# Rows of the Toeplitz matrix by (channel, time), with the lag kernel stored in eight shifted copies

## The diff under test

The rows of the (time, channel) partitions are now (channel, time). `w_src` is laid out with time innermost in memory, while the loops of VectorE's instructions still run with the channel innermost; the transposes read it as `(h t)`, contiguous as before. The lag kernel is stored in eight shifted copies, one for each time, on ScalarE's queue behind one more evacuation; the Toeplitz matrix is then loaded by four DMAs over all 128 partitions, in place of eight over 16. `u_scratch` is read by one DMA in place of eight.

```diff
-        w_src = [ca_region[:, at:at + 4096].rearrange("p (r q t h) -> p r q t h", r=2, q=PAIRS, t=T) for at in (0, 5120)]
+        w_src = [ca_region[:, at:at + 4096].rearrange("p (r q h t) -> p r q t h", r=2, q=PAIRS, t=T) for at in (0, 5120)]
...
-        m_toep = m_region.rearrange("p (g m) -> p g m", g=G)
+        m_toep = m_region.rearrange("p (g m n) -> p g m n", g=P // H, m=KS)
+        m_groups = m_region.rearrange("p (g n) -> p g n", g=P // H)
...
-        k_dram = nc.dram_tensor("k_scratch", [KS, P, LAGS * H], F32)
+        k_dram = nc.dram_tensor("k_scratch", [P, T, KS, P], F32)
...
             sp.wait_ge(s_u_out, 16 * KS)
-            for tau in range(T):
-                sp.dma_start(u_chunk[tau * H:(tau + 1) * H, :, :],
-                             u_dram[:, :, tau, :].rearrange("m (g h) c -> h (m g) c", h=H)).then_inc(s_uchunk, 16)
+            sp.dma_start(u_chunk, u_dram[:].rearrange("m (g h) t c -> (h t) (m g) c", h=H)).then_inc(s_uchunk, 16)
...
-            pool.wait_ge(s_k_out, 16)
-            for tau in range(T):
-                pool.dma_start(m_toep[tau * H:(tau + 1) * H, :, :],
-                               k_dram[:, :, (T - 1 - tau) * H:(2 * T - 1 - tau) * H].rearrange("m (g h) n -> h (m g) n", h=H)).then_inc(s_m, 16)
+            pool.wait_ge(s_k_out, 16 * T)
+            k_groups = k_dram[:].rearrange("(g h) t m n -> (h t) g (m n)", h=H)
+            for part in range(M_PARTS):
+                pool.dma_start(m_groups[:, 2 * part:2 * part + 2, :], k_groups[:, 2 * part:2 * part + 2, :]).then_inc(s_m, 16)
             pool.wait_ge(s_e_ps, 8)
-            pool.wait_ge(s_m, 16 * T)
+            pool.wait_ge(s_m, 16 * M_PARTS)
...
-                                      w_src[d][:, r, q0 + q].rearrange("p t h -> p (t h)"), ident[:, :])
+                                      w_src[d][:, r, q0 + q].rearrange("p t h -> p (h t)"), ident[:, :])
...
-            act.dma_start(k_dram[:].rearrange("m p n -> p m n"), k_sb[:, :].rearrange("p (m n) -> p m n", m=KS)).then_inc(s_k_out, 16)
-
             chunk_inputs_copied(6)
+            k_lags = k_sb[:, :].rearrange("p (m n) -> p m n", m=KS)
+            for tau in range(T):
+                act.dma_start(k_dram[:, tau, :, :], k_lags[:, :, (T - 1 - tau) * H:(2 * T - 1 - tau) * H]).then_inc(s_k_out, 16)
```

More of the change, by code:

```diff
@@ L56 @@
 S5_TILES = 7
+M_PARTS = 4
 BLK = 8
@@ L578, in _ @@
             gate_unit(0)
-            pe.wait_ge(s_uchunk, 16 * T)
+            pe.wait_ge(s_uchunk, 16)
             pe.wait_ge(s_z, 2)
@@ L627, in _ @@
             pe.wait_ge(s_ev, 4)
-            pe.wait_ge(s_m, 16 * T)
+            pe.wait_ge(s_m, 16 * M_PARTS)
             for g2 in range(2):
@@ L633, in _ @@
                         g = m * (P // H) + 2 * j + g2
-                        mx = pe.matmul(bank[g2][m * CH:(m + 1) * CH, j * P:(j + 1) * P], u_chunk[:, g, CH:2 * CH], m_toep[:, g, :],
+                        mx = pe.matmul(bank[g2][m * CH:(m + 1) * CH, j * P:(j + 1) * P], u_chunk[:, g, CH:2 * CH], m_toep[:, 2 * j + g2, m, :],
                                   start=(j == 0), stop=False, skip_group_check=True)
```

## The computation

```
def s5_mixer(u, u_ctx, a_re, a_im, log_step, b_re, b_im, c_re, c_im, d_skip, w_glu, b_glu, with_ctx_out):
    y = u * d_skip
    for direction in range(2):
        ab, bb = s5_discretize(a[direction], log_step[direction], b[direction])
        hc = s5_scan(orient(u_ctx), ab, bb)                 # h[t] = ab * h[t-1] + bb @ u[t]
        h  = s5_scan(orient(u), ab, bb, s0=hc[:, -1])
        y  = y + orient(s5_readout(h, c[direction]))        # Re(C h)
    return s5_glu(y, w_glu, b_glu)

x = x + ga1 * merge_branches(s5, sgu, gate_logits, ...)     # modulated, gated, projected
x = x + ga2 * conv_ffn(modulate(rms_norm(x)), w_up, conv_w, conv_b, w_down)
out = rms_norm(x, g_final)
```

## Where the time went without the edit

| | |
|---|---|
| time, median of 3 runs | 464.09 us (463.8 to 465.14) |
| profiled execution, its own time | 465.78 us |
| its span in the profile | 463.8 us |
| TensorE matmul busy | 449.5 us, 97% of the span |
| VectorE busy | 406.5 us, 88% |
| ScalarE busy | 116.8 us, 25% |
| mean granted clock of TensorE | 0.995 |
| DMA | 98.47 MB, 24604 packets, 7608 of them under 512 B |
| chain that ended last | PE 60%, DVE 31%, DMA 7% |

### Its profile

How to read it: one execution, slowest core, us unless ns; L and a number is a source line. 1 busy time by engine, 2 the same in 40 slices (tenths; PEclk the granted TensorE clock), 3 DMA queues, 4 the chain that set the end, 5 groups by cost and what they waited for, 6 DMA issues and landing times.

```text
span 463.8 us, 7680 instructions
## 1 busy us (share of the span) xinstructions
PE 449.5 (97%) x2637; PEld 346.5 (75%) x2637; DVE 406.5 (88%) x817; ACT 116.8 (25%) x216; POOL 45.3 (10%) x73
## 2 busy tenths in 40 slices
PE   8999999989999997999999999999999999999995
PEld 5777857878888886885478888888888887444454
DVE  4599999999999867969836999999999999899974
ACT  5423355135104023201152222122122122200002
POOL 2001100002104222000000111011011011000000
PEclk9999999999999998999999999999999999999999
DMA  8994499743999999989069554564554354400002
GB/s 299 418 421 159 142 335 102 284 160 72 107 219 416 412 395 400 415 348 392 1 256 407 200 185 152 208 226 165 197 204 154 141 181 66 162 0 0 1 0 90
DMA packets 24604, 98.47 MB, mean 212 GB/s; under 512 B 7608, under 2 KB 9280, under 8 KB 16128
## 3 DMA queue, kind: packets, MB, share of 16 engines
q1 hardware_dynamic: 14592, 72.34, 44.5%
q0 software_dynamic: 5056, 18.61, 12.9%
q10 hardware_dynamic: 4928, 7.14, 4.2%
HBM read 95.49 MB, written 2.60 MB: 211 GB/s over the span
## 4 chain that ended last, share of the span: by engine, by line
PE 60%; DVE 31%; DMA 7%; issue 1%; ACT 1%; SPq 0%; DVEq 0%; ACTq 0%
PE bank L756 33%; DVE s_region L1052 13%; PE bank L767 12%; PE bank L667 5%; PE bank L711 5%; DVE z_region L1052 4%; DMA s_region<-mod_w 3%; DVE s_region L1171 2%; DMA s_region<-up_w 2%; PE bank L688 2%; DMA ctx_region<-ctx_t 2%; DVE merge_tmp L1052 1%; DVE s_region L1309 1%; DVE s_region L1421 1%; DVE h_all L1225 1%
## 5 line engine op out<-in xcount | busy, mean ns | idle before, releaser
L756 PE MATMUL bank<-h_all,s_region 128*128 128x256 f32 x704 | 152.3, 379 | 0.2 <-ACT h_all L966 0.2
L756 PEld LDWEIGHTS bank<-h_all,s_region 128*128 128x128 f32 x704 | 133.2, 190 | 19.1 <-ACT h_all L966 0.6
L1571 DVE SCALAR_TENSOR_TENSOR ctx_region<-ctx_region,pk_sb 128x189 f32<-128x189 f32 (+2 forms) x352 | 130.1, 441 | 0.3 <-DVE ctx_region L1571 0.2
L573 PE MATMUL bank<-h_all,ring_region 128*128 128x256 f32 x256 | 56.2, 380 | 0.1
L573 PEld LDWEIGHTS bank<-h_all,ring_region 128*128 128x128 f32 x256 | 48.4, 190 | 7.2 <-issue 0.4
L767 PE MATMUL bank<-s_region,ring_region 128*128 128x512 f32 (+1 forms) x132 | 47.9, 522 | 0.7 <-DMA s_region<-up_w 0.7
L767 PEld LDWEIGHTS bank<-s_region,ring_region 128*128 128x128 f32 x132 | 25.0, 190 | 23.2 <-issue 20.6
L984 ACT ACTIVATE ctx_region<-bank 128x512 f32<-128x512 f32 x22 | 13.1, 597 | 113.3 <-PE bank L756 60.1
L1052 DVE TENSOR_TENSOR s_region<-s_region,power 128x2048 f32<-128x2048 f32 (+1 forms) x16 | 38.1, 2419 | 0.2
L396 POOL TENSOR_TENSOR ring_region<-gates,ctx_region 128x256 f32 x22 | 17.3, 784 | 178.2 <-ACT gates L992 178.2
L482 PE MATMUL bank<-h_all,ring_region 128*128 128x256 f32 x128 | 31.1, 389 | 0.2 <-ACT h_all L829 0.2
(11 more groups left out here) (242 smaller groups left out, 538.1 us busy)
## 6 DMA issues: line engine op xcount, KB each, us to landing
s_region<-up_w SPq DMA_DIRECT2D x33, 1024.0 KB, 4.9
ring_region<-ring_w SPq DMA_DIRECT2D x20, 1024.0 KB, 9.3
s_region<-mod_w POOLq DMA_DIRECT2D x20, 512.0 KB, 15.3
s_region<-early_w SPq DMA_DIRECT2D x4, 1024.0 KB, 21.8
s_region<-out_w SPq DMA_DIRECT2D x4, 1024.0 KB, 13.0
gates<-mod_w ACTq DMA_DIRECT2D x8, 512.0 KB, 5.4
gates<-early_w SPq DMA_DIRECT2D x2, 1024.0 KB, 10.7
s_region<-k_scratch POOLq DMA_DIRECT2D x8, 256.0 KB, 12.0
```

What stands on the lines that cost most here:

```text
L573: mx = pe.matmul(bank[5 - j % 2][:, mm * TOK:(mm + 1) * TOK], ring[:, u % RING, (mm * KD + k) * P:(mm * KD + k + 1) * P], h_x[:, k, :], st ...
L756: mx = pe.matmul(bank[s % 3][:, half * TOK:(half + 1) * TOK], up_ring[:, s, (half * KD + k) * P:(half * KD + k + 1) * P], h2[:, k, :], sta ...
L1571: dve.scalar_tensor_tensor(out=o, in0=a, scalar=cw[:, tile[half], (dy + 1) * 3 + dx + 1], in1=o, op0=ALU.mult, op1=ALU.add).then_inc(s_con ...
```

## Timing with the edit

Slower: a run takes 2.1% more time than it did.

| | before | after |
|---|---|---|
| time, median | 464.42 us (463.8 to 466.61, 5 runs) | 473.27 us (473.15 to 477.61, 5 runs) |
| ratio to before, 95% interval | | 1.0209 (1.0168 to 1.0251) |
| span of the profiled execution | 463.8 us | 471.4 us |
| VectorE busy | 406.5 us | 418.1 us |
| DMA | 98.47 MB, 24604 packets | 100.08 MB, 25053 packets |

The change made the kernel slower, by 8.9 us between the medians and 7.6 us between the two profiled spans. The two differ because the profiled execution of the kernel before was one of its longer ones (465.78 us, 1.4 above the median of 464.42), while that of the kernel after lay at its median (473.23 us).

The account below looks back on a forecast made before the run. VectorE was taken to bound the kernel up to 112 us, then TensorE, continuous but for one 2.48 us gap. 464.1 + 11.5 (strided steps) - 2.5 (gap) = 473.1; forecast 473 us, range 467 to 479.

Parts of the forecast that it names:

- VectorE sets the pace up to 112 us, without slack: Up to 112 us VectorE runs with 0.1 us idle between operations; its last evacuations release TensorE's gate matmuls at 112.23.
- The step costs 0.7 ns an element, 11.5 us: Before 112 us, eight VectorE operations of 2048 elements with 32-byte steps each pay 0.7 ns more an element, 11.5 us total.
- ScalarE's 1.0 ns an element: ScalarE's strided-output gelu takes 2058 ns for 1024 elements, contiguous SiLU 1058; by this figure VectorE's eight operations cost 16.4 us.
- The matrix's way can give back only TensorE's one gap, 2.5 us: At 179.57 us TensorE waits 2.48 us for the S5 gelu behind VectorE's modulation sums; at most this gap goes.
- the clock behind it: After TensorE's gap at 179.57 us, perhaps 1 us of clock could also go; not in the sum.
- 473 us: Forecast time of the whole kernel, from a sum of 473.1 us; chance of being slower 0.86.
- The wider load frees the modulation loads 5 to 8 us earlier, in spite of the larger store: GpSimd waits for the Toeplitz matrix to 138.8 us; the wider load should free its modulation loads some 5 to 8 us earlier.
- The single read of u gives nothing: One read of u in place of eight gains nothing, as u is needed only long after it lands.

## Review

### Why the prediction held, and which of its steps did not

The main cause of the measured outcome, 473.27 us against 464.42, is the time-innermost layout of the sources of `w_in_s5`. VectorE's loops still ran over the channel, so four products wrote, and four sums read and wrote, with a step of 32 bytes. The sums went from 2287 to 3878 ns and the mean of all eight products from 2286 to 3094, together 12.8 us. With this layout alone put into the kernel before it took 477.18 us against 464.22. With it alone taken out of the kernel after, that took 461.37. The rest of the change gave back about 4 us by the medians.

- *VectorE sets the pace up to 112 us, without slack.* Right. The gate matmuls that its evacuations release moved from 112.23 to 125.14 us, 12.91 for 12.8 us of longer operations. Inside that stage TensorE now stood idle for 2.7 and 3.5 us more and ran partly at a lower clock (0.91 granted from 75 to 95 us), which cost nothing, as VectorE was last.
- *The step costs 0.7 ns an element, 11.5 us.* Right mechanism, 1.3 us too small: the sums of this kernel show (3878 - 2287) / 2048 = 0.78 ns. The figure was taken from an operation of 448 elements with wide steps, 949 ns, less about 620 ns for 448 contiguous ones; in plain proportion to 512 in 692 ns these take 605, which would have given 0.77. ScalarE's 1.0 ns an element was no measure for VectorE. By the Trainium skill ("SBUF — State Buffer", the note on SBUF cachelines in "Door 1: The DMA port swizzle") SBUF is accessed in lines of 16 bytes and each access to a new line pays. The trace agrees at 32 bytes. The same note puts the free step for fp32 at 4 elements; measured by itself, 2 elements were free and 4 cost the full 1.5 us an operation, and the measurement decides.
- *The matrix's way can give back only TensorE's one gap, 2.5 us.* The wait was the right one, the amount too small. The gap closed (2.79 us between starts in the two profiles), and the clock behind it gave 1.75 more (32 matmuls in 7.07 instead of 8.83 us, mean granted clock of the stretch 1.00 instead of 0.85), which the prediction named as perhaps 1 us and left out of its sum. The two profiles differ by 0.73 us more late in the kernel, in a stretch of the down projection that took between 19.07 and 19.80 us over all kernels run, 19.80 and 19.29 in two that load the matrix the same way; it can't be booked to the change. (The gap was not the only one either: TensorE also stood idle for 0.67 us at 160 us and 0.56 us at 235 us, and for much the same in the kernel after.) The medians show less than these profiles, as the profiled execution of the kernel before was 1.4 us over its median: about 4 us (477.18 us with the layout alone, 473.27 with the whole change).
- *473 us.* The cost was put some 1.4 us too low and what comes back, by the medians, some 1.6 us too low. The two errors cancel. That the forecast lies within 0.3 us of the measured time is luck; that the kernel is slower by some 9 us, and for this cause, is not.
- *The wider load frees the modulation loads 5 to 8 us earlier, in spite of the larger store.* Right for this kernel: measured from the start of the gate matmuls, GpSimd was released at 18.7 us instead of 26.6. From the first load to the release it took 11.7 us instead of 25.8, and from the store to the first load 9.9 instead of 4.0. What the prediction did not see is that neither the copies nor the wide load was needed. With the single store and the eight loads put back, only to partitions eight apart, GpSimd was released at 15.4 us, sooner, and the kernel took the same 473.26 us. The kernel before with these partitions for the loads of the matrix and of u, and nothing else changed, took 461.28 against 464.84 us (it left out the matching permutation of `w_in_s5`). There each load covers 16 partitions spread over all 128, not 16 in a row. Against these loads the wide ones saved 3.5 us (11.7 for 15.2 from first load to release) and the eight copies cost 6.7 (9.9 for 3.2 from the store to the first load). By the Trainium skill ("SBUF — State Buffer", "Door 1: The DMA port swizzle") the rate of a DMA depends on how many of 16 ports its partitions reach; by its table 16 in a row reach four and 16 that lie eight apart reach eight. The trace agrees: the rate in that stage went from a plateau near 100 to one near 190 GB/s with the same packets.
- *The single read of u gives nothing.* Nothing contradicts it: no compute engine waited for u in any profile. It was not run alone.

Open: with contiguous sources in the kernel after, the time lay between 460.25 and 464.62 us. The profiled execution had one gate unit (32 matmuls) at 9.92 instead of 7.17 us under a granted clock of 0.76. Why that comes in some executions was not tested. Nor was a kernel with the new layout whose VectorE loops run over time instead of over the channel.

### What to carry to other kernels

When a layout is turned so that a transfer gets better packets, look at which engine's loops now step through it, and whether that engine sets the pace there; here 12.8 us on VectorE bought back about 4 us of waiting for transfers. Before adding copies to widen a DMA, try spreading the partitions that each transfer covers: here that gave 3.6 us with the same bytes and packets. Everything else with these rows (here `w_in_s5`) has to follow the new order, though, and what that costs without the strided layout was not measured. A gap of TensorE costs more than its length when a lower granted clock follows it: 2.48 us idle was followed by 1.75 us of slower matmuls.

### What the runs showed of the hardware

- VectorE, fp32, 2048 elements a partition, `tensor_tensor`: 2.29 us for steps of 1 and 2 elements, 3.8 us for 4 and 8, 3.6 us for 16. It made no difference which operand had the step, and output and first input together cost no more than one.
- Eight loads of 256 KB in 512 B packets, issued by GpSimd: 25.8 us from first issue to release with 16 partitions in a row each, 16.3 us with partitions eight apart, with no other difference between the kernels but the same choice for u. Four loads of 512 KB over all 128 partitions took 11.7 us.
- TensorE, fp32: 32 matmuls of 256 columns took 7.07 us where no gap stood before them, and 8.83 us behind 2.48 and behind 3.66 us of idle time. The mean granted clock of the stretches that hold them was 1.00, 0.85 and 0.86.
